# A hybrid mixer kernel on eight cores: recurrence fronts of both head pairs first, memory products in three single-pass terms, tail stages among the others

## The edit

Buffers: the second pair's `a` and `kk` get buffers of their own (`A` grows from 17 to 22 blocks, with `B` laid over its last five), as do its decays `DC` and its bonus product. With them the fronts of both pairs run in chain "a", before the first pair's value transposes and inversion; chain "b" begins at the second pair's value transposes and still waits for the first pair's end.

Memory: it is handed in turned (channels on the partitions), and its norm is a square (ScalarE), a sum over channels (VectorE, then a matmul with a matrix of -1), a product with the gain (GpSimd) and with the reciprocal root (VectorE). It and the weights wk and wv are split in a high (ScalarE copy) and a low part (GpSimd subtraction), and every product is three fp32r matmuls with 256 moving columns. There were 64 (mk) fp32 matmuls of 256 columns and 128 (mv) of 128 columns, and 16 transposes; there are now 64 x 3 and 64 x 3 matmuls of 256 columns, and no transpose. The sixteen 1024-element weight parts are split one by one (chain "w").

Order: the tail is a chain of its own ("z") in MERGE, with memory pieces between its stages; the tiles, the pieces and the loads have a new order, the loads as the string LOADS gives it. The tail's products use other PSUM banks (`rw` and `tn` instead of `pj`).

```diff
-FIRST_TILES = (("rw", 0, "k"), ("rw", 0, "v"), ("s", 0, "k"))
+FIRST_TILES = (("rw", 0, "k"), ("rw", 1, "k"), ("s", 0, "k"))
...
+    ('s', 0, 'q'), ('rw', 0, 'r'), ('rw', 0, 'v'), ('rw', 1, 'r'), ('rw', 1, 'gate'), ('s', 0, 'v'), ('rw', 1, 'v'), ('cv', 0, 'glu'), ('s', 0, 'gate'),
+    ('cv', 0, 'gate'), ('cv', 1, 'glu'), ('cv', 1, 'gate'), ('rw', 0, 'gate'), ('s', 1, 'gate'), ('s', 1, 'v'), ('s', 1, 'k'), ('s', 1, 'q'),
+    ('cv', 1, 'val'), ('cv', 0, 'val'), ('h', 0, 'gate'), ('h', 1, 'q'), ('h', 0, 'q'), ('h', 0, 'f'), ('h', 0, 'i'), ('h', 1, 'gate'), ('h', 1, 'f'),
+    ('h', 1, 'i'), ('mk', 0), ('mk', 4), ('mk', 3), ('mk', 1), ('mk', 7), ('mk', 2), ('mk', 5), ('mv', 0), ('mk', 6), ('mv', 1), ('mv', 2), ('mv', 3),
...
-    'a p13 a p11 a2 p13 a p5 a p6 a s p a2 s p a p9 a p a p s p3 s p4 a p7 s a p8 s p a s p3 a2 p s p2 a p a p a p a2 '
...
+    'p11 a p9 a2 p3 a p6 a2 p4 a p15 a p8 a p7 a p2 a2 p a s p a p3 s p2 a p2 a p4 a p2 s p4 s2 p8 a p a p3 a p8 s a '
...
+    'c g2 p2 g p g p g2 p4 g p2 c g2 c p g2 p2 b2 g b2 g m b c b2 w b2 c b m g m b2 m2 b c m3 g c b c m w b g w c2 b '
+    'c p3 g p3 c h p2 w p3 h c p4 b p w h p2 c2 p4 h p2 w p5 c p4 c p5 h w h p2 c2 p3 c p2 h p h p w p4 c2 p2 h p h w '
+    'p h b c p h b p5 h p w p h p2 h p h2 p4 c p4 w h2 c p w p c p h p2 h p c h p3 w p c p9 h p3 z w2 p16 z w p5 z p2 '
+    'z p2 z p z3 p z3 p5 z6 ')
+
+LOADS = "L2 S2 L S2 L5 S L4 S L3 S L3 S L2 S L M2 O3 L O L8 X L4 E"
...
-        halves(rec, ("tok", "v", i), lambda h: [proj("rw", i, "v")])
+    for i in range(2):
+        before = [("rfin", 0)] if i else []
+        halves(rec, ("tok", "v", i), lambda h: [proj("rw", i, "v")] + before)
         step(rec, ("bon", i))
-        halves(rec, ("tok", "b", i), lambda h: [("rwb", i)])
-        halves(rec, ("tok", "k", i), lambda h: [("rwb", i)])
-        step(rec, ("low", i))
+        halves(rec, ("tok", "b", i), lambda h: [("rwb", 1)] + before)
+        halves(rec, ("tok", "k", i), lambda h: [("rwb", 1)] + before)
+        step(rec, ("low", i), ("rwb", 1))
...
-    full = [proj(*t) for t in TILE_ORDER if not unsplit(t)]
-    mem = [(("mn", 0), full), (("mn", 1), full), (("mT", 0), [("mn", 0)]), (("mT", 1), [("mn", 1)])]
+    mem = []
+    step(mem, ("msq",), *[proj(*t) for t in TILE_ORDER if not unsplit(t)])
+    step(mem, ("msum",))
+    step(mem, ("mrs",))
+    for q in range(2):
+        step(mem, ("mnorm", q))
+    step(mem, ("mhi", 0))
+    for q in range(2):
+        step(mem, ("mlo", q))
+        if q == 0:
+            step(mem, ("mhi", 1))
+
+    users = [(t, p) for t in TILE_ORDER if of_memory(t) for p in weight_parts(t)]
+    split = []
+    for n, (t, p) in enumerate(users):
+        slot = [proj(*users[n - SPLIT_SLOTS][0])] if n >= SPLIT_SLOTS else [("msq",)]
+        step(split, ("mws",) + t + (p,), *slot, *raw_needs(t, p))
+
+    tail = []
+    step(tail, ("mix", 0), ("rfin", 0), ("rfin", 1), ("cfin",), ("hfin", 0), ("hfin", 1), ("sbo", 1))
+    for stage in (("mix", 1), ("hT",), ("x2n",), ("query", 0), ("query", 1)):
+        step(tail, stage)
+    step(tail, ("score", 0), *[proj("mk", j) for j in range(4)])
+    step(tail, ("qend",))
+    step(tail, ("pT", 0))
+    step(tail, ("score", 1), *[proj("mk", j) for j in range(4, 8)])
+    step(tail, ("value", 0), proj("mv", 0), proj("mv", 1))
+    step(tail, ("final", 0), proj("mv", 2), proj("mv", 3))
+    for stage in (("pT", 1), ("final", 1), ("value", 1), ("fend",), ("fin",)):
+        step(tail, stage)
 
     def cut(chain, *firsts):
         at = [0] + [n for n, (stage, _) in enumerate(chain) if stage in firsts] + [len(chain)]
         return [chain[a:b] for a, b in zip(at, at[1:])]
 
-    first, second = cut(rec, ("lora", 1, 0))
+    first, second = cut(rec, ("tok", "v", 1, 0))
     h0, h1 = cut(hgrn, ("hgate", 1))
     s0, s1 = cut(stick, ("sv", 1))
-    return {"a": first, "b": second, "g": h0, "h": h1, "c": conv, "s": s0, "t": s1, "m": mem}
+    return {"a": first, "b": second, "g": h0, "h": h1, "c": conv, "s": s0, "t": s1, "m": mem, "w": split, "z": tail}
...
-    return [("mT", 1)] if kind[0] in ("mk", "mv") else []
+    return [("mlo", 1)] + [("mws",) + kind + (p,) for p in weight_parts(kind)] if of_memory(kind) else (
+        raw_needs(kind) if unsplit(kind) else [])
...
-    s += [("mix", n) for n in range(2)] + [("hT",), ("x2n",), ("query", 0), ("score", 0), ("query", 1), ("pT", 0), ("score", 1)]
-    s += [("value", 0), ("pT", 1), ("value", 1), ("final", 0), ("final", 1), ("fin",)]
...
-        memT, keysT = sb("memT", [P, KT, M]), sb("keysT", [P, KT, M])
-        vals = sb("vals", [P, M // P, D])
-        rows, hxT = sb("rows", [P, D]), sb("hxT", [P, KT, P])
+        mem_hi, mem_lo = sb("mem_hi", [P, KT, M], F32R), sb("mem_lo", [P, KT, M], F32R)
+        keysT, vals = sb("keysT", [P, KT, M]), sb("vals", [P, M // P, D])
...
-            A = st.enter_context(nc.sbuf_tensor("A", [P, 17, T], F32))
+            A = st.enter_context(nc.sbuf_tensor("A", [P, 22, T], F32))
             raw = st.enter_context(nc.sbuf_tensor("raw", [P, 1 + T], F32))
             xm = st.enter_context(nc.sbuf_tensor("xm", [P, HALF], F32))
-            B = st.enter_context(nc.sbuf_tensor("B", [P, 5, T], F32))
+        B = A[:, 17:22, :]
         wo_sb = sb("wo_sb", [P, KT, D])
-        _under = sb("under", [P, 8, T])
...
-        rS, rC, ra, rkk, rVt, rBt, rKt, rTT, rP1 = 1, 2, 3, 5, 8, 9, 10, 11, 12
+        rS, rC, rVt, rBt, rKt, rTT, rP1 = 1, 2, 8, 9, 10, 11, 12
+        ra, rkk = (3, 21), (5, 0)
...
+            pool.wait_ge(sem("mem_sq"), 1)
+            gain = c0("mg", 0, KT).unsqueeze(2).broadcast_to([P, KT, M])
+            done(pool, nc.gpsimd.tensor_tensor(mem_raw, mem_raw, gain, ALU.mult), "mem_gained")
+
+            def mlo(q):
+                half = slice(q * KT // 2, (q + 1) * KT // 2)
+                pool.wait_ge(sem("mem_hi"), q + 1)
+                done(pool, nc.gpsimd.tensor_tensor(mem_lo[:, half, :], mem_raw[:, half, :], mem_hi[:, half, :].bitcast(F32), ALU.subtract), "mem_lo")
+
+            def mws(*a):
+                kind, part = tuple(a[:-1]), a[-1]
+                e, raw_ = split_slot(kind, part), loose[:, raw_slot(kind, part)]
+                pool.wait_ge(sem("mw_hi"), mem_parts.index((kind, part)) + 1)
+                done(pool, nc.gpsimd.tensor_tensor(wlo[:, e], raw_, whi[:, e].bitcast(F32), ALU.subtract), "mw_split")
+
...
+            def mem_piece(kind, h, k):
+
+                key = kind + (h,)
+                if k == 0:
+                    pj.pe_open(pe, key)
+                    pe.wait_ge(sem("mem_lo"), 2)
+                    pe.wait_ge(sem("mw_split"), mem_parts.index((kind, weight_parts(kind)[-1])) + 1)
+                bank, of = pj.bank(key), split_slot(kind)
+                if kind[0] == "mk":
+                    a, b, out = (whi[:, of, k, :], wlo[:, of, k, :]), (mem_hi[:, k, :], mem_lo[:, k, :]), bank[:, 0:M]
+                else:
+                    m, other = slice(k // KT * P, (k // KT + 1) * P), split_slot(kind, 1)
+                    pair = slice(of, None, other - of) if other < of else slice(of, other + 1, other - of)
+                    a = mem_hi[:, k % KT, m], mem_lo[:, k % KT, m]
+                    b = whi[:, pair, k % KT, :], wlo[:, pair, k % KT, :]
+                    out = bank[:, k // KT * M:(k // KT + 1) * M].rearrange("p (e n) -> p e n", n=P)
+                mm(out, a[0], b[0], start=k % KT == 0, stop=False)
+                mm(out, a[0], b[1], start=False, stop=False)
+                ins = mm(out, a[1], b[0], start=False, stop=k % KT == KT - 1)
+                if k == piece_list(kind)[-1][1]:
+                    pj.pe_post(ins, key)
...
-                    pe.wait_ge(sem("bars_ready"), p + 1)
+                    pe.wait_ge(sem("bars_ready"), 2)
...
+            def msq():
+                act.wait_ge(sem("mem_loaded"), 32)
+                done(act, av(mem_sq, mem_raw, ACT.Square), "mem_sq")
+
+            def mrs():
+                act.wait_ge(sem("mem_sum"), 1)
+                copy_out(rw, ("mrs",), mem_rs, func=ACT.Ln, scale=-1.0 / D, bias=eps_ap(RMS_EPS))
+                exp(mem_rs, mem_rs, scale=-0.5, name="mem_rs")
+
+            def mhi(q):
+                half = slice(q * KT // 2, (q + 1) * KT // 2)
+                act.wait_ge(sem("mem_normed"), q + 1)
+                done(act, nc.scalar.copy(mem_hi[:, half, :], mem_raw[:, half, :]), "mem_hi")
+
+            def mws(*a):
+                kind, part = tuple(a[:-1]), a[-1]
+                loose_ready(act, kind, part)
+                slot_free(act, kind, part)
+                done(act, nc.scalar.copy(whi[:, split_slot(kind, part)], loose[:, raw_slot(kind, part)]), "mw_hi")
...
-                    act.wait_ge(sem("rw_done"), p)
+                    act.wait_ge(sem("bars_ready"), p)
...
+            def msum():
+                dve.wait_ge(sem("mem_sq"), 1)
+                ok(V.tensor_reduce(mem_sum, mem_sq.rearrange("p k m -> p m k"), AX.X, ADD), "mem_sum")
+
```

(148 more changed lines are left out.)

272 lines of the change are left out of this document (118 added, 154 removed), and 16 rows, old and new, of tables (MERGE, TILE_ORDER).

## What the kernel has to compute

```python
h = rms_norm(x, norm_mix[l])
p = h @ w_in[l]                            # 1024 x 1024 times 1024 x 3904, fp32
y_a = rwkv7_mixer(...)                     # 4 heads of 64: two head pairs of 128 channels
y_b = conformer_conv_mixer(...)            # causal depthwise convolution, width 31
y_c = hgrn2_mixer(...)
y_d = stick_breaking_mixer(...)
x = x + jnp.concatenate([y_a, y_b, y_c, y_d], axis=-1) @ w_out[l]
hx = rms_norm(x, norm_xattn[l])
mn = rms_norm(mem, norm_mem[l])            # 256 memory rows of 1024
# memory_cross_attention(hx, mn, wq, wk, wv, wo):
q, k, v = hx @ wq, mn @ wk, mn @ wv        # 4 heads of 256
s = einsum('bthd,bmhd->bhtm', q, k) * 256 ** -0.5
p = softmax(s)
x = x + einsum('bhtm,bmhd->bthd', p, v).reshape(B, T, 1024) @ wo
return rms_norm(x, norm_final)
```

## Where the time went without the edit

| | |
|---|---|
| time, median of 3 | 484.92 us (483.07 to 503.92) |
| the profiled execution | 481.45 us |
| its span, slowest core / all cores | 479.7 us / 474.5 to 479.7 us |
| PE matmul busy | 430.0 us, 90% of the span, 4680 instructions |
| PE weight load busy | 337.8 us, 70% |
| VectorE (DVE) busy | 253.3 us, 53% |
| ScalarE (ACT) busy | 185.0 us, 39% |
| GpSimd (POOL) busy | 62.2 us, 13% |
| mean granted TensorE clock, by core | 0.942 to 0.955 |
| DMA | 45.95 MB, mean 96 GB/s |

### Its profile

How to read it: one execution, slowest core, us unless ns; L and a number is a source line. 1 busy time by engine, 2 the same in 40 slices (tenths; PEclk the granted TensorE clock), 3 DMA queues, 4 the chain that set the end, 5 groups by cost and what they waited for, 6 DMA issues and landing times.

```text
span 479.7 us, 11120 instructions; the slowest of 8 cores (474.5 to 479.7 us)
## 1 busy us (share of the span) xinstructions
PE 430.0 (90%) x4680; PEld 337.8 (70%) x4680; DVE 253.3 (53%) x492; ACT 185.0 (39%) x340; POOL 62.2 (13%) x57
## 2 busy tenths in 40 slices
PE   1999999998999979947799999986899999999984
PEld 0484877887777757836687878864778899848941
DVE  2992979797534441678653234666546653220212
ACT  3652213848531302793741115155446223303212
POOL 3860474313003021000002100010000000000000
PEclk9999999999999995985999999995599999998999
DMA  7793123204101002420130000073647444694001
GB/s 199 186 255 117 44 81 96 89 0 133 46 5 37 13 1 81 145 82 2 46 89 1 3 1 3 4 223 134 221 129 235 127 127 128 208 318 175 1 0 44
DMA packets 13009, 45.95 MB, mean 96 GB/s; under 512 B 1568, under 2 KB 1696, under 8 KB 11424
## 3 DMA queue, kind: packets, MB, share of 16 engines
q1 hardware_dynamic: 12672, 44.20, 30.3%
q0 software_dynamic: 288, 1.05, 0.6%
HBM read 44.72 MB, written 0.52 MB: 94 GB/s over the span
## 4 chain that ended last, share of the span: by engine, by line
PE 79%; DVE 9%; ACT 7%; issue 3%; DMA 2%; POOL 1%; SPq 0%; DVEq 0%; ACTq 0%
PE bank L844 11%; PE bank L821 10%; PE bank L823 8%; PE bank L822 8%; PE bank L841 6%; PE units L856 5%; PE bank L1261 3%; PE bank L1170 3%; PE bank L1204 3%; PE bank L856 2%; ACT B L1291 2%; ACT A L1291 2%; DVE A L1575 2%; DVE B L1917 2%; PE units L791 2%
## 5 line engine op out<-in xcount | busy, mean ns | idle before, releaser
L821 PE MATMUL bank<-act_hi,whi 128*128 128x512 f32 x168 | 72.8, 433 | 1.6 <-POOL wlo L762 1.6
L823 PE MATMUL bank<-act_hi,wlo 128*128 128x512 f32 x168 | 66.8, 398 | 0.0
L822 PE MATMUL bank<-act_lo,whi 128*128 128x512 f32 x168 | 66.6, 397 | 0.0
L844 PE MATMUL bank<-h_own,loose 128*128 128x128 f32 (+1 forms) x288 | 50.8, 322 | 0.0
L761 POOL TENSOR_SCALAR whi<-wraw 128x512 fp32r<-128x512 f32 x24 | 22.4, 935 | 201.7 <-PE bank L823 186.4
L844 PEld LDWEIGHTS bank<-h_own,loose 128*128 128x128 f32 x288 | 43.5, 217 | 5.1 <-issue 2.8
L856 PEld LDWEIGHTS units<-A 64*64 64x64 f32 x1504 | 37.0, 135 | 9.6 <-issue 5.4
L856 PE MATMUL units<-A 64*64 64x64 f32 x1504 | 41.4, 221 | 2.2 <-ACT A L1424 1.4
L821 PEld LDWEIGHTS bank<-act_hi,whi 128*128 128x128 f32 x168 | 31.9, 190 | 14.7 <-issue 7.4
L762 POOL TENSOR_TENSOR wlo<-wraw,whi 128x512 fp32r<-128x512 f32 x24 | 37.1, 1546 | 2.0
L823 PEld LDWEIGHTS bank<-act_hi,wlo 128*128 128x128 f32 x168 | 31.9, 190 | 7.5
(11 more groups left out here) (286 smaller groups left out, 669.4 us busy)
## 6 DMA issues: line engine op xcount, KB each, us to landing
loose<-in_w_tiles SPq DMA_DIRECT2D x34, 512.0 KB, 4.0
wraw<-in_w_tiles SPq DMA_DIRECT2D x24, 256.0 KB, 2.9
A<-in_x SPq DMA_DIRECT2D x8, 512.0 KB, 6.0
w_out_sb<-in_w_out SPq DMA_DIRECT2D x4, 1024.0 KB, 7.7
wq_sb<-in_wq SPq DMA_DIRECT2D x4, 1024.0 KB, 11.7
wo_sb<-in_wo SPq DMA_DIRECT2D x4, 1024.0 KB, 20.9
rows<-in_mem POOLq DMA_DIRECT2D x1, 512.0 KB, 5.2
hxT<-in_mem POOLq DMA_DIRECT2D x1, 512.0 KB, 5.7
```

What stands on the lines that cost most here:

```text
L821: mm(bank, wh, act_hi[:, k, cols], start=k == 0, stop=False)
L822: mm(bank, wh, act_lo[:, k, cols], start=False, stop=False)
L823: ins = mm(bank, wl, act_hi[:, k, cols], start=False, stop=k == KT - 1)
L844: ins = mm(bank[:, 0:dst_cols(act)], w, act, start=k == 0, stop=k == KT - 1)
```

## Expected

The prediction took TensorE to bound the kernel where the change acts. Its terms, -13 - 3 - 9 - 6 + 5 = -26 us, gave 459 us, with a range of 445 to 475 us.

## On the chip

The kernel now needs 1.0% more time.

The changed kernel takes 488.73 us (median of 13 executions), the kernel before 484.33 us beside it (13 executions). The ratio is 1.0102, with a 95% interval of 1.0078 to 1.0127: about 1% slower, where 5% faster was forecast. A few executions (in these two sets those near 504 us) lie in a disturbed state of the chip, with a lower granted clock on some of the cores; here and in the experiments the medians include them and the ratios leave them out.

A forecast was written before the change was run, and what follows sets the result against it.

The forecast's parts named there:

- Memory products: Keys and values of the memory: 384 products at 0.115 us, 44 us instead of 57 us, removing 13 us.
- GpSimd and the norm: Before the memory products: serial norm chain, about 6 us gain and 3 us per half's low part, unfilled; adds 5 us.
- The strongest way to the other side: Memory products: GpSimd's 50 us of low parts, with the norm chain ahead, sets their pace; kernel ends at about 488 us.
- The middle: Second pair's front no longer waits behind first pair's end; of 10 us idle and about 8 us clock loss, 9 us back.
- The transposes: Memory preparation on TensorE: the 16 transposes go away, removing another 3 us.
- The tail: Last 40 us of the kernel: memory products fill gaps, regaining 6 us of 8 us idle.

## Looking back

### Why the prediction was wrong

Forecast were 459 us, 445 to 475; measured were 488.73 us, a ratio of 1.0102 to the kernel before (1.0078 to 1.0127), so even the sign was wrong. Two steps failed: what GpSimd's new work does to VectorE was no term of the sum (16 us), and the gain in the middle of the kernel (9 us) did not come.

**The main cause of the outcome.** GpSimd now subtracts the low parts of sixteen weight parts (2.36 us each) before and beside the memory products, and while it does, a VectorE instruction that reads two tensors from SBUF stands. A convolution tap (one shifted multiply-add) of 0.35 us takes 2.1 to 2.5 us there, and three in a row take 7.17 us. TensorE works through a fixed order in which products wait for what VectorE makes behind those taps (the levels of the HGRN mixer, 6.9 us of waiting), and it idles 10.5 us of the 83.0 us between the first memory product and the first query. With the sixteen subtractions cut to 8 of 1024 elements, and nothing else touched, the kernel took 472.85 us (0.977 of the kernel before), that stretch 69.1 us, VectorE's busy time in it fell from 41.6 to 27.8 us, and that wait to 0.8 us. So 16 us of the forecast's gain went there, enough by itself to turn a gain into a loss. The prediction took TensorE as the limit where the change acts; in the chain of work that ended last its share fell from 79% to 58%, and VectorE's rose from 9% to 21%. That an instruction is held, and not slowed by a shared rate, is shown by the subtractions issued in eight pieces each: the taps fell to 0.35 to 0.59 us with the same bytes moved.

Point by point:

- *Memory products, -13 us, at 0.115 us each.* Right: they start 0.118 us apart, and 384 of them make 45 us, where 57 us were reckoned for the fp32 ones. With the subtractions cut, the stretch of the products is 16.5 us shorter than before (69.1 against 85.6 us), of which 2.8 us are products that moved to the tail, so about 13.7 us. In the changed kernel as it is, the stretch shortened by only 2.6 us (85.6 to 83.0 us), because the preparation of the operands took the saving. With fp32 products in the changed order it took 79.0 us, 4 us less than with the single passes and their preparation.
- *GpSimd and the norm, +5 us in the sum.* This is the main step that failed. GpSimd's time was priced as time on GpSimd, and its effect on VectorE was no term at all; it was 16 us. The 5 us for the norm chain came out as a size: cut to 8 of 256 rows it gave back 5 us (483.75 us), though its GpSimd instructions took 3.6 us (gain) and 2.4 us (each low part), where 6 and 3 us were reckoned. But it was no addition to before, whose stretch from the last projection product to the first memory product was 37.1 us, 7.4 us of them loose tiles, and is now 30.4 us.
- *The strongest way to the other side, 488 us.* The number came out by luck, the mechanism didn't. It had GpSimd as the pacemaker at 3.1 us a part; a part took 2.36 us, and TensorE waited 1.4 us for GpSimd in all. The right suspect was named for the wrong act.
- *The middle, -9 us.* The second pair's front, run early, was to close the gap behind the first pair's end. This is the second step that failed. The wait that it named is gone (7.3 us for the second pair's values; in 180 to 220 us TensorE is busy for 36.75 of 40 us at full clock, against 30.25 us at 0.78). But the gaps moved to 60 to 140 us (from 76.8 to 73.0 us busy) and to 220 to 300 us (from 75.1 to 68.8 us), and the last projection product ends at 328.5 us instead of 311.6 us. Of these 16.9 us, 3.1 us are more idle time (35.2 against 32.1 us). The rest is busy time, and most of it is work that stood behind this point before: 7.4 us of loose tiles (64 instructions at 0.115 us), and about 130 further instructions, nearly all small products of the recurrence and of HGRN (3743 instructions against 3549 in all). Up to the first memory product TensorE is busy as long as before (307.5 against 308.8 us) and idles 11.6 us more, 8.5 us of it in the norm's stretch, which the loose tiles no longer fill. So this part of the kernel became 10.2 us longer, and even with the norm and the subtractions cut it was 2.6 us longer than before (351.3 against 348.7 us). What the early front alone is worth against the old order is open. In the new order it is needed: put behind the first pair again it made the kernel 43 us slower, 531.64 us.
- *The transposes, -3 us.* The sixteen of them had 3.6 us of busy time. They stood in the stretch of the norm, in which TensorE idled 7.8 us already, and no run shows what their removal was worth.
- *The tail, -6 us.* Memory products were to fill its gaps. From the first query to the end it took 44.7 us and takes 45.1 us, with 24 more memory products in it (23 more instructions recorded), 2.8 us of work. So it gave about 2.4 us.

With both measured costs taken out together, subtractions and norm, the kernel took 467.73 us, 21 us under the changed one. The forecast without its 5 us for the norm would be 454 us, so about 14 us are still missing (17 us by the spans of the two traces, 479.0 and 465.0 us). The trace of that kernel shows where: the part up to the first memory product is 2.6 us longer than before, where 12 us less were forecast (middle and transposes), and the stretch from the first query to the end is 44.8 us against 44.7 us, where 6 us less were forecast; the stretch of the products between them is 16.7 us shorter, of which 2.8 us moved to the tail. Why the first part didn't shorten is open.

### What to carry to other kernels

A GpSimd instruction costs twice: its own time, and the time for which it holds VectorE instructions that read two tensors from SBUF (here sixteen of 2.36 us cost the kernel 16 us). Before you move elementwise work to an idle GpSimd, read what VectorE has to do in the same stretch; an instruction that grows from 0.35 to 2.1 us beside a GpSimd one, and ends with it, is the sign in the trace. Making a product cheaper pays only if making its operands doesn't disturb the engine on which the next wait ends, and a low busy share of GpSimd (13% before the change, 22% after) is no proof of that. And work that fills a gap is missed when it moves: with the loose tiles ahead of it, TensorE idled 16.3 us in the norm's stretch, against 7.8 us before.

### What the runs showed of the hardware that was not expected

- The hold lasts for one instruction and goes both ways: three GpSimd subtractions of 2.36 us took 9.04 us when the record of a VectorE scan of 2.02 us started 0.04 us ahead of theirs. A tap whose record started 0.05 us ahead of a subtraction stood all the same, 2.55 us.
- VectorE instructions with one operand from PSUM and one tensor from SBUF were untouched: 0.28 us at 349.19 us, where GpSimd had started at 349.17 us.
- A GpSimd subtraction of 128 elements per partition takes 0.46 us and one of 1024 takes 2.36 us, so cutting one in eight makes 3.4 to 3.9 us of it. Short pieces spare VectorE and tax GpSimd, and here the one ate most of the other: against the kernel before, the ratio was 1.000 in pieces, 1.0102 whole and 0.977 with the subtractions cut.
